# Two jobs of one weight chunk taking turns product by product, each in its own PSUM bank

**Trace summary.** How to read it: one execution, slowest core, us unless ns; L and a number is a source line. 1 busy time by engine, 2 the same in 40 slices (tenths; PEclk the granted TensorE clock), 3 DMA queues, 4 the chain that set the end, 5 groups by cost and what they waited for, 6 DMA issues and landing times.

```text
span 1661.7 us, 23333 instructions
## 1 busy us (share of the span) xinstructions
PE 1613.8 (97%) x7858; PEld 1340.1 (81%) x7858; DVE 1293.5 (78%) x1030; ACT 1039.8 (63%) x842; POOL 493.2 (30%) x398
## 2 busy tenths in 40 slices
PE   6999999999969999999999999999999999999996
PEld 5799888878858888888888888888888888888883
DVE  5644542266578999998999989999989999989995
ACT  4232223244347777777777777777777777777773
POOL 4959993000011222223222223222223222223121
PEclk9999999999989999999999999999999999999997
DMA  5231122135369999999999999999999999999982
GB/s 221 78 106 51 54 99 81 72 127 203 127 219 419 373 376 372 365 377 365 367 373 370 373 366 372 369 375 364 374 367 368 370 371 369 371 369 366 369 306 107
DMA packets 77378, 478.62 MB, mean 288 GB/s; under 512 B 14456, under 2 KB 14592, under 8 KB 23136
## 3 DMA queue, kind: packets, MB, share of 16 engines
q1 hardware_dynamic: 65024, 455.25, 71.5%
q0 software_dynamic: 9392, 17.08, 4.3%
q10 hardware_dynamic: 2928, 5.83, 0.9%
HBM read 471.24 MB, written 23.27 MB: 298 GB/s over the span
## 4 chain that ended last, share of the span: by engine, by line
PE 89%; DMA 3%; DVE 3%; POOL 1%; ACT 1%; issue 1%; POOLq 0%; SPq 0%; ACTq 0%; DVEq 0%
PE bank L1716 20%; PE bank L1717 20%; PE bank L1720 20%; PE bank L1455 14%; PE bank L1475 3%; DMA big<-h_rows,get 2%; PE bank L1698 2%; PE bank L1666 2%; PE bank L1708 2%; PE bank L1704 2%; PE bank L1557 1%; DVE w_lo L1043 1%; PE bank L1546 1%; DMA big<-x 1%; ACT t_hi L772 0%
## 5 line engine op out<-in xcount | busy, mean ns | idle before, releaser
L1289 DVE TENSOR_TENSOR w_lo<-ring,w_hi 128x2048 fp32r<-128x2048 f32 x384 | 873.1, 2287 | 67.7 <-ACT w_hi L936 61.9
L936 ACT ACTIVATE w_hi<-ring 128x2048 fp32r<-128x2048 f32 x384 | 737.1, 1920 | 265.5 <-PE bank L1720 265.5
L1717 PE MATMUL bank<-w_hi,x_lo 128*128 128x512 f32 x1032 | 402.4, 390 | 0.0
L1716 PE MATMUL bank<-w_hi,x_hi 128*128 128x512 f32 x1032 | 402.4, 390 | 0.0
L1720 PE MATMUL bank<-w_lo,x_hi 128*128 128x512 f32 x1032 | 276.2, 389 | 0.0
L1717 PEld LDWEIGHTS bank<-w_hi,x_lo 128*128 128x128 f32 x1032 | 193.7, 188 | 41.3
L1720 PEld LDWEIGHTS bank<-w_lo,x_hi 128*128 128x128 f32 x1032 | 193.7, 188 | 40.6
L1716 PEld LDWEIGHTS bank<-w_hi,x_hi 128*128 128x128 f32 x1032 | 194.1, 188 | 38.7
L710 POOL DMA_INDIRECT sums<-big,put x32 | 51.0, 1595 | 584.8 <-ACT big L977 584.8
L1716 PE MATMUL bank<-w_hi,a_hi 128*128 128x512 f32 x512 | 202.4, 395 | 0.0
L1717 PE MATMUL bank<-w_hi,a_lo 128*128 128x512 f32 x512 | 199.5, 390 | 0.0
(11 more groups left out here) (302 smaller groups left out, 2056.6 us busy)
## 6 DMA issues: line engine op xcount, KB each, us to landing
ring<-we SPq DMA_DIRECT2D x389, 1024.0 KB, 7.0
ring<-wt SPq DMA_DIRECT2D x33, 1024.0 KB, 4.9
big<-x ACTq DMA_DIRECT2D x8, 512.0 KB, 8.8
sums<-big SPq DMA_DIRECT2D x4, 512.0 KB, 2.8
h_rows<-big SPq DMA_DIRECT2D x4, 512.0 KB, 2.7
big<-sums SPq DMA_DIRECT2D x4, 512.0 KB, 5.2
out<-big SPq DMA_DIRECT2D x4, 512.0 KB, 2.6
big<-dmask SPq DMA_DIRECT2D x1, 1024.0 KB, 9.5
```

The costliest lines, as they stand in the source:

```text
L936: act.activation(w_hi[hi_slot(s)], ring[:, ring_slot(s), :], ACT.Copy).then_inc(w_rounded, 1)
L1289: TT(w_lo[slot], ring[:, slot, :], w_hi[hi_slot(s)].bitcast(F32), ALU.subtract).then_inc(w_split, 1)
L1716: MM(dst, hi[:, k0 + k, :], w_h[:, k, :], start=(first and k == 0), stop=False)
L1717: MM(dst, lo[:, k0 + k, :], w_h[:, k, :], start=False, stop=False)
```

**Starting point.**

| what | us |
|---|---|
| median of 3 runs | 1663.59 (1663.07 to 1664.0) |
| the profiled execution | 1663.55 |
| its span | 1661.7 |
| TensorE (PE) busy | 1613.8, 97% of the span |
| PE's share of the chain that ended last | 89% |
| VectorE (DVE) busy | 1293.5, 78% |
| ScalarE (ACT) busy | 1039.8, 63% |

**Reference program.**

```python
h = rms_norm(x, norm_mix_g[layer])
proj = h @ w_in[layer]
u_s5, q, k, v, g_ret, gate_a, gate_b = jnp.split(proj, SPLIT_POINTS, axis=-1)
y_s5 = s5_mixer(u_s5, ...)
y_a = y_s5 @ w_branch_s5[layer]
...
y_b = (jax.nn.silu(g_ret) * ret) @ w_branch_ret[layer]
merged = jax.nn.sigmoid(gate_a) * y_a + jax.nn.sigmoid(gate_b) * y_b
x = x + merged @ w_out[layer]
...
x = x + moe_ffn(h2, ...)   # top 4 of 32 experts
```

**Modification.** A new helper, `in_pairs`, replaces `channel_major` for u, q0 and q1, k0 and k1, g0 and g1, ga, yb and ya. It claims the banks of two neighbouring jobs first, and then issues each product for the first job and the same product for the second, until both end together. The number of products, their operands and their order within one bank stay; the emptying engines' programs are untouched.

```diff
+            def in_pairs(name, c0, rhs, k_tiles, first, jobs):
+
+                r_hi, r_lo = rhs
+                per = CH // k_tiles // P
+                for m in jobs[::2]:
+                    w_h, w_l = chunk(c0 + m // per, k_tiles)
+                    b = [start(f"{name}{m + o}") for o in range(2)]
+                    for k in range(k_tiles):
+                        if m == 0 and first:
+                            pe.wait_ge(*first(k))
+                        for n, (w, r) in enumerate(((w_h, r_hi), (w_h, r_lo), (w_l, r_hi))):
+                            for o in range(2):
+                                c = ((m + o) % per) * P
+                                last = MM(b[o][:, :], w[:, k, c:c + P], r[:, k, :], start=(k == 0 and n == 0),
+                                          stop=(k == k_tiles - 1 and n == 2))
+                                if k == k_tiles - 1 and n == 2:
+                                    last.then_inc(bank_full, 1)
+
-            channel_major("u", C_U, hT, KD, lambda k: emptied(f"xT{k}"))
-            channel_major("q", C_Q, hT, KD, None, range(2))
+            in_pairs("u", C_U, hT, KD, lambda k: emptied(f"xT{k}"), range(4))
+            in_pairs("q", C_Q, hT, KD, None, range(2))
...
-            channel_major("k", C_K, hT, KD, None, range(2))
+            in_pairs("k", C_K, hT, KD, None, range(2))
...
-            channel_major("g", C_G, hT, KD, None, range(2))
+            in_pairs("g", C_G, hT, KD, None, range(2))
...
-            channel_major("ga", C_GA, hT, KD, None)
+            in_pairs("ga", C_GA, hT, KD, None, range(KD))
...
-            channel_major("yb", C_BRET, (gs_hi, gs_lo), KD, None)
-            channel_major("ya", C_BS5, (zg_hi, zg_lo), 4, lambda k: (zg_split, k + 1))
+            in_pairs("yb", C_BRET, (gs_hi, gs_lo), KD, None, range(KD))
+            in_pairs("ya", C_BS5, (zg_hi, zg_lo), 4, lambda k: (zg_split, k + 1), range(KD))
```

**Estimate beforehand.** Where the change acts, TensorE was taken to bound the kernel, busy nearly without a gap from 44 to 421 us. Four delays summing to 7.1 us plus 0.8 us for the clock gave 1671.5 us, range 1667.8 to 1674.0.

**After the run.** Run time stayed within half a per cent, up by 0.4%.

The changed kernel takes 1669.48 us (median of 6 runs, 1668.43 to 1672.23) against 1663.51 us for the kernel before (6 runs, 1660.91 to 1664.0): 1.004 times as long, 95% interval 1.003 to 1.0051, so 6.0 us or 0.4% slower. The profiled execution took 1668.43 us, with a span of 1666.6 us, 4.9 us more than before.

A forecast was written before the change was run, and what follows sets the result against it.

The forecast's parts named there:

- Products in turns are not faster or slower: In all paired jobs: alternating banks removes nothing, products keep 0.2267 us each, as bank switches cost or give nothing.
- The way to a faster kernel that it named, 0.2133 us a product: 720 paired products starting 0.2133 us apart give back 9.6 us, time about 1661; chance of a faster kernel 0.05.
- The wait for q1's bank, 2.8 us, and for k1's bank, 2.5 us: Last transposes, ua7 and hT7, wait for two rotaries instead of one: 2.8 us and 2.5 us more.
- The delay around the first gb job, 0.6 us: Before the outputs beside gb1, VectorE's work comes about one ScalarE emptying, 0.6 us, later behind ga7.
- VectorE's delay in ya, 1.2 us: VectorE's first emptying of ya moves behind 24 products, 1.2 us later; TensorE waits for VectorE at the seventh block.
- A surcharge of 0.8 us for a clock that falls behind the two new waits: Behind the two long waits the clock may drop for a moment, up to 1.4 us each; 0.8 us added.

**Why the prediction was right, and which of its terms were off.**

The main cause of the 6.0 us is the waits for banks that are emptied later. Jobs take the eight PSUM banks in turn. The last group of the ua transposes needs the bank of q1, the last group of the hT transposes that of k1. When their products take turns, q0 and q1 (or k0 and k1) become full one product apart, and VectorE, which needs 2.8 to 3.1 us for the rotary of one, does both only then. So TensorE stands 2.57 us ahead of the one group (0.38 before) and 2.27 us ahead of the other (none before); between the first ua transpose and the first product of v it takes 55.40 us instead of 50.19, 5.2 us more. Three changes of the kernel isolate it. With q and k put back to one job after the other, and the 624 other products still in turns, the kernel took 1663.34 us against 1663.31 for the kernel before. With only q and k in turns, 96 products, it took 1670.49. With everything in turns but the two transpose groups issued later, inside the next job, it took 1663.35. The smaller costs, about 1.25 us around the gb jobs and in ya, remain in the first and the last of these and are made up in their traces by q0 and q1, where the clock no longer fell (11.02 us instead of 12.39).

**Products in turns are not faster or slower: right.** The prediction read from the kernel before that changing the bank every 12 products (ya) costs as much as every 24, and concluded that changing it with every product gives nothing. ga's 192 products take 43.52 us in both orders, ya's 96 take 21.76. The way to a faster kernel that it named, 0.2133 us a product, did not occur. The Trainium skill, "TensorE: Matmul & The Clock Gate", section "Back-to-back issue gap", gives about 216 ns between isolated products of 512 columns and about 131 ns in sustained streams; these traces show 226.7 ns for fp32r products with a weight load each, whatever the bank, and the measurement decides.

**The wait for q1's bank, 2.8 us, and for k1's bank, 2.5 us: right.** The prediction let the last transposes of each group wait for two rotaries instead of one. Measured from the timelines, ua0 to the next transposes behind q2 takes 2.76 us more, and hT0 to the first product of k2 2.46 us more.

**The delay around the first gb job, 0.6 us: too large.** The prediction let VectorE's work behind ga7, the last job of ga, come one ScalarE emptying later, and with it the outputs that TensorE makes beside gb1. The stretch from v to ya grew by 0.23 us (288.86 to 289.09), and by 0.25 in the two other kernels that pair ga, and not at all in the two that do not. The step left out that the first job of a pair ends one product, 0.23 us, ahead of the second, so that ScalarE starts with its emptying earlier by that much: it empties the last two jobs of ga from 277.48, when gb0 begins at 277.51, where before the last one's emptying began 0.20 behind gb0's first product.

**VectorE's delay in ya, 1.2 us: 1.0.** The prediction let VectorE empty ya's first bank only behind 24 products and TensorE meet that delay in the first job behind ya. The size is off by the same 0.23 us. VectorE's first emptying of ya came 5.42 us behind ya's first product (404.97 - 399.55) and not 5.65. The rest of the step held: VectorE has no idle time from there on, TensorE meets it at the seventh row block of the first job behind ya, and the stretch from ya's first product to the second job behind ya grew from 27.64 to 28.66 us, in each kernel that pairs ya and in no other.

**A surcharge of 0.8 us for a clock that falls behind the two new waits: this step failed for the profiled execution.** Neither of the two new waits brought the clock down in it. Instead a drop that the kernel before had is missing: behind its 3.06 us wait ahead of q0 the granted clock stood at 0.5 (1.2 GHz) for a while and q0 and q1 took 12.39 us; in the changed kernel the wait is 2.54 us, the clock stays at 1.0 (2.4 GHz), and they take 11.05, 1.3 us less. Two things were overlooked. u in pairs claims its second bank before its first product, so u starts later (19.09 to 19.44 us in the four kernels that pair it, 18.55 and 18.57 in the two that do not) and leaves a shorter wait behind it. The clock fell at q0 and q1 in both traces with u one job after the other and in none of the four with u in pairs; that this gives time back is not shown, as the kernel with only u in pairs took 1662.46 us against 1663.31, a ratio of 0.9996 (0.9986 to 1.0006). And the clock need not fall at the same place: with u in pairs it fell within u itself in three of the four traces, where it cost nothing, and in the fourth, the changed kernel, nowhere in these stages. The surcharge is real elsewhere: with only q and k in turns the clock did fall behind the wait for q1's bank, and ua0 to v0 took 56.57 us instead of 55.40. It fell within q0 and q1 there too (12.62 us instead of 11.05). With these two drops that kernel's trace is 1.5 us longer from q0 to the second job behind ya than the fully changed one's (385.66 against 384.20 us), though it has less of the change; the medians, 1670.49 and 1669.48 us, lie 1.0 us apart, but their ranges overlap.

The profiled execution of the changed kernel was also the fastest of its six, with the highest granted clock on average over its span, 0.988. The others had 0.987 (1668.87 us) and four times 0.986 (1669.41 to 1672.23 us). A drop like the one ahead of q0 before (0.56 on average from 43.5 to 47 us) lowers the average of a whole span by about 0.001, an estimate from these figures. This suggests that most executions had one or two drops more than the profiled one, and for the median the surcharge may have been of the right size; where those drops lay is not shown.

The sum by the traces is 5.2 + 0.2 + 1.0 = 6.4 us of waits, less up to 1.3 us of clock; the prediction had 7.1 + 0.8 = 7.9, and the measured medians differ by 6.0. In the one profiled pair the span grew by 4.9: these 6.4, less 1.3, plus 0.35 for a later start of q0 (it varies from 43.5 to 44.0 us over all six kernels), less 0.6 behind the first job of the output projection, which no part of the change explains and which lies within the spread of the runs. That the clock's course explains the spread of the changed kernel (1668.43 to 1672.23) fits the averages above, but it is not shown, as each kernel has one trace only.

**What to carry to other kernels.**

Before two jobs are interleaved, ask who needs their buffers next, and when: the first job of a pair becomes full one job later, both are emptied back to back, and whatever waits for the second one's buffer waits one emptying longer. Where buffers go round in turn, count forward by their number from each paired job; if a short item stands there and the emptying is long (here 2.8 us against 0.4 us for a group of transposes), move that item behind work that needs neither. And read from stages that change banks at different rates whether a change of bank costs anything, before building on it.

**What the runs showed of the hardware.**

- A product of 512 columns, fp32r, with a weight load for each, starts 226.7 ns behind the last one at the full clock, whether it adds into the same bank or into another each time (43.52 us for 192, 21.76 us for 96, in both orders).
- Waits of 2.3 to 2.6 us do not by themselves fix what TensorE's clock does. Behind a 2.57 us wait ahead of ua7 it stayed at 2.4 GHz in one kernel and was at 1.2 GHz in another. TensorE's instructions up to q0 are the same in the changed kernel and the three others with u in pairs, yet u began at the full clock behind a wait of 1.28 us in the one, and slowed in the others behind waits of 1.83 to 2.45 us. The Trainium skill, "TensorE: Matmul & The Clock Gate", section "What's actually happening", says that the number of slow products varies between runs of one kernel; these four traces agree, as the same instructions went either way in them, though the waits ahead of u differed and no kernel here was traced twice.
- Each such drop on the path cost 1.2 to 1.6 us (12.39 and 12.62 us against 11.05 for q0 and q1, 56.57 against 55.40 for the stretch behind them); where a wait for other work stood behind it, it cost nothing.
- Executions of one kernel differ in their average granted clock. In 25 of the kernel before, the three at 0.986 took 1664.6 us on average, the eleven at 0.987 1663.8, the seven at 0.988 1662.4 and the four at 0.989 1661.8. The ten of the kernel with q and k put back show no such order: seven at 0.987 took 1663.2 us on average, one at 0.988 and one at 0.989 1663.9 each.
